# Two-layer diffusion backbone on one core: a rearranged opening, side products gathered over ten tiles, expert weights packed by partition

### What does this kernel compute?

```python
def ada_chunks(cvec, w, b):
    m = jax.nn.silu(cvec) @ w + b
    return jnp.split(m, ADA_CHUNKS, axis=-1)

def modulate(h, shift, scale):
    return h * (1 + scale) + shift

# in first_block, for each layer i
mx = [m[:, None, :] for m in ada_chunks(c, ada_w[i], ada_b[i])]
mc = ada_chunks(c_ctx, ada_w[i], ada_b[i])
hx = modulate(rms_norm(x, norm1_g[i]), mx[0], mx[1])
hc = modulate(rms_norm(ctx, norm1_g[i]), mc[0], mc[1])

def ec_moe(h, w_router, w_gate, w_up, w_down):
    ...
    xs = h[bidx, idx]
    hid = jax.nn.silu(jnp.einsum('becd,edf->becf', xs, w_gate)) * jnp.einsum('becd,edf->becf', xs, w_up)
    y = jnp.einsum('becf,efd->becd', hid, w_down) * gate.astype(h.dtype)[..., None]
    return jnp.zeros_like(h).at[bidx, idx].add(y)
```

### What does the change do?

It has four parts. The small vectors are laid out as columns on the host and come in two loads; behind them the same stage asks for the six tiles of input rows and the first three tiles of `ada_w`. The stages of conditioning and first norm become one, `opening`: squares, roots and scalings and the turns of the first two row tiles stand beside the four products, which accumulate in one bank. For this the two conditioning columns lie at another place of the 32 stationary columns for each tile of `ada_w`, so that each product falls on rows of its own, and one turn of four matmuls with 8 moving columns serves the four tiles. In the convolutions the ten side products of a half are treated in the same way: VectorE adds each bank to a row buffer, and one turn follows at the end. The weights of the experts are packed on the host, so that each partition of a load reads one piece of 16 KB in place of four pieces of 4 KB, and gate and up come in one load in place of two. The stage's GpSimd work (masks) is the same as before.

```diff
--- before.py
+++ after.py
...
     core.iota = core.sb(ctx, "iota", 2 * CAPX)
     core.zero = core.sb(ctx, "zero", 1)
     core.eps = core.sb(ctx, "eps", 1)
-    pieces, at = {}, 0
+    core.col0, at = {}, 0
     for name, _ in VECTORS:
-        n = int(np.prod(dram[name].shape)) // P
-        pieces[name] = (at, n)
-        at += n
-    groups = -(-at // P)
-    core.cols = core.sb(ctx, "cols", groups * P)
-    core.col0 = {name: first for name, (first, _) in pieces.items()}
+        core.col0[name] = at
+        at += int(np.prod(dram[name].shape)) // P
+    core.cols = core.sb(ctx, "cols", at)
     width = {n: int(np.prod(dram[n].shape)) for n in HEADED}
-    heads = core.sb(ctx, "heads", sum(width.values()))
+    core.heads = core.sb(ctx, "heads", sum(width.values()))
     core.head, first = {}, 0
     for n in HEADED:
-        core.head[n] = heads[:, first:first + width[n]]
+        core.head[n] = core.heads[:, first:first + width[n]]
         first += width[n]
     core.c2 = core.sb(ctx, "c2", KT, 2)
-    copies = []
-    for name, (first, n) in pieces.items():
-        source, done = flat_rows(dram[name]), 0
-        while done < n:
-            g, r = (first + done) // P, (first + done) % P
-            k = min(n - done, P - r)
-            copies.append((g, r, source[done:done + k, :]))
-            done += k
-    with ExitStack() as own:
-        rows = core.sb(own, "vector_rows", groups, P)
-        with core.stage("rows_loaded", "rows_blank", "made", "turned", "copied") as (
-                block, rows_loaded, rows_blank, made, turned, copied):
-            @block.sync
-            def _(sp):
-                sp.wait_ge(rows_blank, 1)
-                for g, r, source in copies:
-                    sp.dma_start(rows[r:r + source.shape[0], g, :], source).then_inc(rows_loaded, 16)
-                for n in HEADED:
-                    letters = " ".join("abcd"[:len(dram[n].shape)])
-                    source = dram[n].rearrange(f"{letters} -> ({letters})")
-                    sp.dma_start(core.head[n], source.partition_broadcast(P)).then_inc(rows_loaded, 16)
-                core.ring.feed(sp, None)
-
...
-                dve.memset(rows[:], 0.0).then_inc(rows_blank, 1)
...
-                dve.wait_ge(turned, 1)
-                dve.tensor_copy(core.cols[:], core.bank[0][:, 0:groups * P]).then_inc(copied, 1)
-
-            @block.tensor
-            def _(pe):
-                pe.wait_ge(made, 3)
-                pe.wait_ge(rows_loaded, 16 * (len(copies) + len(HEADED)))
-                for g in range(groups):
-                    last = pe.transpose(core.bank[0][:, g * P:(g + 1) * P], rows[:, g, :], core.ident[:])
-                last.then_inc(turned, 1)
-
-            @block.scalar
-            def _(act):
-                act.wait_ge(copied, 1)
-                for i, name in enumerate(("c", "c_ctx")):
-                    first = core.col0[name]
-                    act.activation(core.c2[:, :, i], core.cols[:, first:first + KT], ACT.Silu)
+
+
+def constants(core, X):
+
+    with core.stage("columns_loaded", "heads_loaded", "made") as (block, columns_loaded, heads_loaded, made):
+        @block.sync
+        def _(sp):
+            sp.dma_start(core.cols[:], core.dram["columns"]).then_inc(columns_loaded, 16)
+            sp.dma_start(core.heads[:], core.dram["headed"].partition_broadcast(P)).then_inc(heads_loaded, 16)
+            for t in range(TT):
+                sp.dma_start(X[:, t, :], input_rows(core, t)).then_inc(core.input_loaded[t // 2], 16)
+            core.ring.feed(sp, None)
+
+        @block.gpsimd
...
+        @block.scalar
+        def _(act):
+            act.wait_ge(columns_loaded, 16)
+            for i, name in enumerate(("c", "c_ctx")):
+                first = core.col0[name]
+                act.activation(core.c2[:, :, i], core.cols[:, first:first + KT], ACT.Silu)
+            act.wait_ge(heads_loaded, 16)
 
 
 def columns(core, name, index=0, count=KT):
@@ -334,22 +302,30 @@
 ADA_FIRST = 4
 
 
-def ada_multiply(core, pe, bank, name):
-
+def ada_multiply(core, pe, bank, name, lane=0, first=True, last=True):
 
     w = core.ring.view(name)
+    at = GROUP - 2 - 2 * lane
     for k in range(KT):
         group = slice(GROUP * (k % TILES), GROUP * (k % TILES) + GROUP)
-        last = pe.matmul(bank[group, :], core.c32[:, k, :], w[:, k, :], start=(k < TILES), stop=(k >= KT - TILES))
+        done = pe.matmul(bank[group, :], core.c32[:, k * GROUP + at:(k + 1) * GROUP + at], w[:, k, :], start=(first and k < TILES),
+                         stop=(last and k >= KT - TILES))
+    return done
+
+
+def ada_turn(core, pe, target, rows, tiles):
+
+    for c in range(4):
+        last = pe.matmul(target[:, c, :], rows[:, c * P:(c + 1) * P], core.ada_pick[:, 0:2 * tiles], start=True, stop=True)
     return last
 
 
-def ada_turn(core, pe, target, rows):
-
-
-    for c in range(4):
-        last = pe.matmul(target[:, 2 * c:2 * c + 2], rows[:, c * P:(c + 1) * P], core.ada_pick[:], start=True, stop=True)
-    return last
+def ada_columns(bank, tiles):
+    return bank[:, 0:8 * tiles].rearrange("p (c x) -> p c x", c=4)
+
+
+def ada_by_tile(bank, tiles):
+    return bank[:, 0:8 * tiles].rearrange("p (c j i) -> p j c i", c=4, i=2)
 
 
 def ada_bias(core, layer, first, last):
@@ -364,56 +340,6 @@
     return dve.scalar_tensor_tensor(out=core.factors[layer][:, n, :, :],
                                     in0=core.mods[layer][:, chunk * KT:(chunk + 1) * KT, :], scalar=1.0, in1=g,
                                     op0=ALU.add, op1=ALU.mult)
-
-
-def ada(core, X):
-
-
-    mod = core.mods[0]
-    with ExitStack() as own, core.stage("moved", "m", "turned", "laid") as (block, moved, m, turned, laid):
-        rows = core.sb(own, "ada_rows", ADA_FIRST, 512)
-
-        @block.sync
-        def _(sp):
-            core.ring.feed(sp, "ada0_0")
-            for t in range(TT):
-                sp.dma_start(X[:, t, :], input_rows(core, t)).then_inc(core.input_loaded[t // 2], 16)
-            core.ring.feed(sp, f"ada0_{ADA_FIRST - 1}")
-
-        @block.tensor
-        def _(pe):
-            def turn(j):
-
-                pe.wait_ge(moved, j + 1)
-                last = ada_turn(core, pe, core.bank[7][:, 8 * j:8 * j + 8], rows[:, j, :])
-                if j == ADA_FIRST - 1:
-                    last.then_inc(turned, 1)
-
-            pe.wait_ge(laid, 3)
-            for j in range(ADA_FIRST):
-                name = f"ada0_{j}"
-                core.ring.wait(pe, name)
-                ada_multiply(core, pe, core.bank[j], name).then_inc(core.ring.used_up(name), 1)
-                if j >= 1:
-                    turn(j - 1)
-            turn(ADA_FIRST - 1)
-
-        @block.vector
-        def _(dve):
-            dve.memset(core.c32[:], 0.0).then_inc(laid, 1)
-            dve.wait_ge(laid, 1)
-            dve.tensor_copy(core.c32[:, :, 0:2], core.c2[:]).then_inc(laid, 1)
-            dve.tensor_reduce(core.ada_pick[:], core.ident[:].rearrange("p (q i) -> p i q", i=GROUP)[:, 0:2, :], AX.X,
-                              ALU.add).then_inc(laid, 1)
-            for j in range(ADA_FIRST):
-                core.ring.done(dve, f"ada0_{j}")
-                dve.tensor_copy(rows[:, j, :], core.bank[j][:]).then_inc(moved, 1)
-            dve.wait_ge(turned, 1)
-            n = 4 * ADA_FIRST
-            dve.tensor_tensor(mod[:, 0:n, :], core.bank[7][:, 0:2 * n].rearrange("p (c i) -> p c i", i=2),
-                              ada_bias(core, 0, 0, n), ALU.add).then_inc(m, 1)
-            dve.wait_ge(m, 1)
-            ada_factor(core, dve, 0, 0)
 
 
 class Renorm:
@@ -671,13 +597,91 @@
         pe.wait_ge(self.sem["moved_on_vector"], self.first(g + 1))
 
 
-def norm_rows(core, X, groups, sources, hT, factor, shift, xn, last_load, gain_source=None, loaded_before=None):
+def opening(core, own, X, last_load):
+
+    mod = core.mods[0]
+    hT = core.sb(own, "hT", KT, T)
+    groups = [[t, t + 1] for t in range(0, TT, 2)]
+    n_first = 4 * ADA_FIRST
+    with ExitStack() as inner, core.stage("laid", "rows_moved", "rows_turned", "biased", "factored", *Renorm.PRE) as (
+            block, laid, rows_moved, rows_turned, biased, factored, *sems):
+        rows = core.sb(inner, "ada_rows", 512)
+        xn = core.sb(inner, "xn", TT, D)
+        junk = core.sb(inner, "squares", D)
+        products, by_column = core.bank[4], core.bank[5]
+
+        def ready(engine, g, q):
+            engine.wait_ge(core.input_loaded[g], 16 * len(groups[g]))
+
+        steps = Renorm(core, inner, sems, groups, lambda t: X[:, t, :], ready,
+                       lambda g, q, i: core.bank[4 * (g % 2) + 2 * q + i], junk[:], lambda g, q, t: xn[:, t, :],
+                       lambda t: hT[:, :, tile_cols(t)], lambda t: core.factor[:, 0, :, int(t < TC)],
+                       lambda t: mod[:, 0:KT, int(t < TC)])
+
+        @block.sync
+        def _(sp):
+            core.ring.feed(sp, last_load)
+
+        @block.tensor
```

(226 more changed lines are left out.)

37 lines of the change are left out of this document (removed).

### What did one profiled run look like?

The page is one execution under the profiler, slowest core; times in us unless marked ns, Lnnn a source line. Parts: engine busy times, 40 slices in busy tenths (PEclk is TensorE's granted clock), DMA queues, the critical chain, the costliest instruction groups (busy, mean ns, idle before and its releaser), DMA issues. The chain is left out here.

```text
span 4243.2 us, 67900 instructions
## 1 busy us (share of the span) xinstructions
PE 3813.8 (90%) x28522; PEld 2510.3 (59%) x28522; DVE 2114.4 (50%) x4172; ACT 885.3 (21%) x2151; POOL 399.2 (9%) x506
## 2 busy tenths in 40 slices
PE   5988989895999987889899598887999999999998
PEld 3577557773344434475677343334358878558877
DVE  2777477655222215576646433334365445565455
ACT  2334234412000003151621100001221001441001
POOL 0023013200111110050600000000000000000000
PEclk9999999997999998999999799998999999999999
DMA  5510430026999981221411699995112222112221
GB/s 214 197 37 12 140 124 17 7 76 230 381 387 383 388 312 70 74 68 40 139 60 61 254 395 399 395 405 192 42 64 80 89 90 75 60 66 101 87 90 55
DMA packets 243980, 674.24 MB, mean 159 GB/s; under 512 B 16585, under 2 KB 30294, under 8 KB 243678
## 3 DMA queue, kind: packets, MB, share of 16 engines
q1 hardware_dynamic: 232270, 650.90, 41.0%
q0 software_dynamic: 9984, 16.78, 1.8%
q10 hardware_dynamic: 1424, 2.23, 0.1%
HBM read 652.85 MB, written 17.02 MB: 158 GB/s over the span
## 5 line engine op out<-in xcount | busy, mean ns | idle before, releaser
L3723 PE MATMUL bank<-weight_ring_extra_b,xs_b 128*32 128x512 f32 x2544 | 281.8, 593 | 8.2 <-DMA weight_ring_extra_b<-in_moe_w_up 8.2
L3723 PE MATMUL bank<-weight_ring,xs_b 128*32 128x512 f32 x1936 | 219.1, 602 | 18.0 <-DMA weight_ring<-in_moe_w_up 11.8
L3815 ACT ACTIVATE moe_silu_b<-bank 128x256 f32<-128x256 f32 x80 | 25.5, 383 | 968.6 <-PE bank L3723 968.6
L2832 PE MATMUL bank<-heads_out_b,swiglu_sums_b 128*128 128x256 f32 x1008 | 224.4, 379 | 0.0
L3826 DVE TENSOR_SCALAR xs_b<-bank,factor_b,mod_b 128x64 f32<-128x64 f32 (+1 forms) x384 | 95.5, 324 | 227.3 <-PE bank L3707 227.3
L2832 PEld LDWEIGHTS bank<-heads_out_b,swiglu_sums_b 128*128 128x128 f32 x1008 | 191.5, 190 | 26.0
L3723 PEld LDWEIGHTS bank<-weight_ring_extra_b,xs_b 128*32 128x32 f32 x2544 | 79.3, 110 | 184.4 <-issue 172.9
L3867 DVE TENSOR_TENSOR heads_out_b<-heads_out_b,bank 128x256 f32<-128x256 f32 x256 | 90.1, 414 | 176.1 <-PE bank L3760 176.1
L1743 POOL TENSOR_TENSOR d_level_b<-d_low_b,d_mask_b 128x256 f32<-128x256 f32 x144 | 116.0, 833 | 552.8 <-DVE d_far_b L2002 550.7
L3780 PE MATMUL bank<-weight_ring_extra_b,moe_hidT_b 128*32 128x256 f32 x2784 | 157.1, 383 | 10.5 <-DMA weight_ring_extra_b<-in_moe_w_down 9.0
L2216 PE MATMUL bank<-hT_b,token_block_sums_b 128*128 128x256 f32 x608 | 145.9, 395 | 15.7 <-DVE hT_b L2350 15.7
(11 more groups left out here) (621 smaller groups left out, 7781.1 us busy)
## 6 DMA issues: line engine op xcount, KB each, us to landing
weight_ring_extra_b<-in_moe_w_down SPq DMA_DIRECT2D x33, 2048.0 KB, 23.6
weight_ring_extra_b<-in_moe_w_gate SPq DMA_DIRECT2D x60, 1024.0 KB, 16.8
weight_ring_extra_b<-in_moe_w_up SPq DMA_DIRECT2D x60, 1024.0 KB, 19.0
weight_ring<-in_ada_w SPq DMA_DIRECT2D x24, 2048.0 KB, 12.4
weight_ring<-in_moe_w_gate SPq DMA_DIRECT2D x48, 1024.0 KB, 16.1
weight_ring<-in_moe_w_up SPq DMA_DIRECT2D x48, 1024.0 KB, 18.9
weight_ring<-in_moe_w_down SPq DMA_DIRECT2D x21, 2048.0 KB, 22.8
weight_ring<-in_ssd_w_in SPq DMA_DIRECT2D x12, 2048.0 KB, 8.4
```

What stands on the lines that cost most here:

```text
L2832: last = pe.matmul(out, lhs[:, k, :], rhs[:, k, :], start=(k == 0), stop=(k == HK - 1))
L3723: last = pe.matmul(in_bank(g)[lanes[c], :], xs[:, e % 2, kt, g * GROUP:(g + 1) * GROUP], w[:, k, :, c * COLS:(c + 1) * COLS], start=(kt == 0),
L3815: last = act.activation(sl[:, g, :], in_bank(g)[:, 0:COLS], ACT.Silu)
```

### What were the times without the change?

| what | value |
|---|---|
| time, median of 3 | 4234.56 us (4232.49 to 4241.36) |
| the profiled execution | 4245.05 us, span 4243.2 us |
| PE busy | 3813.8 us, 90% of the span |
| DVE busy | 2114.4 us, 50% |
| ACT busy | 885.3 us, 21% |
| POOL busy | 399.2 us, 9% |
| HBM read | 652.85 MB, 158 GB/s with what is written over the span |

### What was predicted before the run?

The prediction took transfers and then ScalarE's moves to bound the opening, PE the convolutions and first expert layer, transfers the second; 20 + 15 + 5 = 40 us off 4234.56 gave 4194 us, range 4174 to 4213.

### Did it help?

The edit saved 0.74% of the run time.

The changed kernel takes 4205.62 us, the median of four runs (4202.89 to 4206.61), beside 4233.6 us for the kernel before: a ratio of 0.9926 with a 95% interval of 0.9912 to 0.9941, so it is 31 us faster (25 to 37). Forecast were 40 us, of them 20 in the opening, 15 beside the convolutions and 5 in the experts.

The account below looks back on a forecast made before the run.

Parts of the forecast that it names:

- Opening: Start to the convolution's stage: early requests and row work beside the transfer start it near 48.5 us, 20 us less.
- the last tile lands at 33: Opening: input rows and four weight tiles, at 387 GB/s from about 3 us, need 30 us.
- From the last tile to the factors: Opening: multiplication, turn and factors take 5.6 us as before, giving 38.6.
- The 24 moves: Opening, behind the factors: ScalarE's moves at 0.355 us each take 8.5 us.
- the way to the next stage: Opening, after ScalarE's moves: 1.1 us to the next stage.
- Side products: Convolutions, where PE is the limit: two turns of twenty remain, 18 us removed, 15 us counted as gain.
- 18 us of turns: Convolutions: turns estimated at 20 us, bounded at 40; with two of twenty remaining, 18 us leave PE.
- VectorE's 20 additions: Convolutions: additions from a bank, where VectorE is busy 26 of 40 us, may hold PE up now and then.
- Experts: Expert layers: packed weights give nothing in the first; longer contiguous pieces give 5 us in the second.
- the first layer gains nothing: First expert layer: PE is busy 100 of 100 us, so packed weights give nothing.
- the second is bound by transfers: Second expert layer: PE is busy 86 of 100 us; its 201 MB, 505 us at 399 GB/s, are the limit.
- 1% was counted: Second expert layer: longer pieces may raise the transfer rate by 0 to 2%; 1% counted, 5 us.

### Why was the prediction right in direction and range, and wrong in a term?

The main cause of the measured 31 us is the opening, by the traces; by the runs of one part alone it and the expert weights cannot be told apart in size. Input rows and first weights are asked for from the first microseconds and the norm's row work lies beside the transfer, so that the convolution's stage starts at 51.05 us in place of 68.66: 17.6 us. Most of that comes from the row work: from the factors of the norm to the next stage it now takes 9.3 us in place of 24.3, while the last of the four weight tiles is multiplied only 3.8 us earlier (34.98 in place of 38.78). With the new opening as the only change the kernel took 4222.8 us, 14.4 us less (7 to 22). The second cause is the expert weights in pieces of 16 KB: alone they gave 4221.8 us, 14.8 us less (10 to 20), of which the second expert layer shows 10.5 us in that kernel's trace and 7.4 in the changed one's. The gathered side products gave nothing: alone 4232.9 beside 4236.0 us, a ratio of 0.9997 (0.9985 to 1.0009).

**Opening, forecast 20 us, measured 17.6.** The mechanism was right. (The forecast's terms add up to a start at 48.2 us; it said 48.5.) Forecast was that 11.5 MB flow at 387 GB/s from 3 us on and the last tile lands at 33; it was multiplied from 34.98. Three small things make the 2 us, none of them the rate of the stream. These windows of the changed kernel show 93 and 227 GB/s (last column) before the full rate comes, which is 1.0 MB in 6 us in place of 1.2, or 0.5 us:

```profile
0.00:3.00 3.00, 0.00 (x0) 0.00 (x0) 0.00 (x0) 1.28 (x1) 2.20 (x13) 1.00 0.34 93
3.00:6.00 3.00, 0.00 (x0) 0.00 (x0) 0.00 (x0) 0.31 (x2) 3.00 (x9) 1.00 0.85 227
6.00:9.00 3.00, 0.00 (x0) 0.00 (x0) 0.00 (x0) 0.00 (x0) 2.93 (x10) 1.00 1.02 407
```

Behind that 401 GB/s flowed until 18 us and 361 to 390 until 34. Up to 35 us 12.00 MB had been moved: the columns and heads (0.33 MB by their two loads), which stand ahead of the rows, were not in the sum, an estimated 0.9 us at 387 GB/s. The rest lies between the last bytes and the first matmul: in the last microsecond before it the rate was 93 GB/s.

```profile
DMA packets 6352, 12.00 MB, mean 343 GB/s; under 512 B 1232, under 2 KB 1488, under 8 KB 6352
```

From the last tile to the factors it took 6.8 us and not 5.6: the multiplication took 3.64 us in place of 3.29, and then PE stands for 0.81 us while VectorE copies the rows that it is to turn. Before the change it turned the tile before in that time, and its two turns of 8 records behind the last tile took 1.95 us, about as much as the one turn of 8 records now (1.87). The 24 moves took 8.48 us, as forecast (8.5), and the way to the next stage 0.8 in place of 1.1.

**Side products, forecast 15 us, measured about 1: the step that failed.** The forecast took 18 us of turns away from a PE that is always busy and let VectorE's 20 additions cost 3 us. The turns were priced nearly right: 15.2 us went. Before the change one of them delays the next matmul by 0.8 to 0.9 us from start to start, as in the second half's timeline:

```profile
482.60 0.95 PE L351 MATMUL bank<-ada_pick_b,side_rows_b 128*128 128x2 f32 x8
483.41 2.83 PE L1048 MATMUL bank<-conv_token_sums_b,weight_ring 128*128 128x384 f32 x8
```

Ten of them are 8.5 us in each half, and one of 0.9 is left. The 3 us for the additions are what failed: about 14 us came back. What was missed is that the addition is what now frees a product's bank, and VectorE executes it in its program's order, behind whatever stands there. In the first half the second addition stands behind the decay gates, and these wait for ScalarE's Exp and Ln. ScalarE comes to them only behind its move of a product that PE finishes at 83.5 us. PE's next product needs that bank. PE, VectorE and ScalarE of the changed kernel:

```profile
83.38 1.92 PE L311 MATMUL bank<-weight_ring,c_padded_b 128*32 128x512 f32 x16
91.14 7.55 PE L1059 MATMUL bank<-hT_b,weight_ring 128*128 128x384 f32 x16 [5.83 <-DVE side_rows_b L1380]
...
73.55 0.20 DVE L1581 TENSOR_SCALAR gate_x_b<-gate_x_b 128x96 f32<-128x96 f32 x1
87.40 0.26 DVE L1585 TENSOR_TENSOR gdn_step_b<-gate_x_b,gate_exp_b 128x96 f32<-128x96 f32 x1 [13.64 <-ACT gate_exp_b L1607]
...
90.40 1.48 DVE L1380 TENSOR_TENSOR side_rows_b<-side_rows_b,bank 128x512 f32<-128x512 f32 x2
...
83.49 0.49 ACT L1187 ACTIVATE conv_in_b<-bank 128x384 f32<-128x384 f32 x1 [4.61 <-PE bank L1038]
...
85.41 0.27 ACT L1605 ACTIVATE gate_exp_b<-gate_abs_b 128x96 f32<-128x96 f32 x1
```

VectorE stood still for 13.64 us, as it had before the change (14.11 us there, and PE did not wait), while the addition that PE needed was ready to be made: its product had been finished by 71.6 us. PE lost 5.8 us, and ran its next 16 records in 7.55 us where the same take 5.43 at the upper clock: 2.1 us more (from 92 to 100 us the granted clock was 0.78). With that one addition moved ahead of the gates the wait and the slow records were gone, and the stretch from the stage's start to the scan fell from 174.4 to 169.4 us, which shows the cause of this part.

A second, smaller return sits in four units of each half: the turn used to fill a gap in which VectorE makes `conv_in`. Now the gap is seen:

```profile
466.36 0.85 PE L1089 MATMUL bank<-conv_square_b,ones_b 128*32 128x385 f32 x8
467.74 2.85 PE L1059 MATMUL bank<-conv_token_sums_b,conv_weight_sums_b 128*128 128x384 f32 x8 [0.52 <-DVE conv_in_b L1271]
```

The sums agree with the stretches. Second half: 8.5 us of turns less 0.9 (the one turn left), 2.1 (four waits of 0.52) and 1.1 (a wait for `ada_w`) is 4.4, and 161.7 to 157.4 is 4.3. First half: 8.5 less 0.9, 2.1, 5.8, 2.1 and 0.7 (more waiting for `ada_w`) is 3.1 us lost, and 171.1 to 174.4 is 3.3 lost.

**Experts, forecast 5 us, measured 7.4 in the changed kernel.** That the first layer gains nothing was right: 530.2 us before and after, with PE busy in 100 of 100 us and no wait for a weight. That the second is bound by transfers was right too. The rate was mis-sized: 1% was counted, 5 us. The experts' matmuls themselves got 12.0 us shorter, 2.4%. In the middle of the layer the rate rose from 399 to 407 GB/s, 2%, and in a window of 50 us near the end of the stream from 409 to 426, 4%. The first row is that window of the kernel before, the second of the changed one:

```profile
DMA packets 5202, 20.43 MB, mean 409 GB/s; under 512 B 228, under 2 KB 228, under 8 KB 5197
...
DMA packets 1463, 21.32 MB, mean 426 GB/s; under 512 B 161, under 2 KB 161, under 8 KB 161
```

With the host's packing and the single load kept but the pieces cut to 4 KB again, the kernel took 4234.4 us beside 4236.0, so it is the length of the pieces. Whether it acts by the smaller number of packets itself or by the loads that are then in flight side by side was not separated. By the Trainium skill, "DMA: Bandwidth & Descriptors", section "Why small descriptors are slow (HBM only)", a packet bears some 3 cycles on top of one for each 32 bytes; an estimate from that page is 1.7% between 4 and 16 KB. The trace shows more than twice that in the window of 50 us, and the measurement decides. The same page, section "Where 436 GB/s comes from", states a ceiling of 435 GB/s for the 16 ports into SBUF and lets the HBM side bind such transfers at about 358; the trace's 426 lie just below the first and above the second, and the measurement decides here too.

A part of this gain goes back at once. At the start of the layer the first gather of tokens lands later, in the middle of the weights' stream. PE's longest wait for it, before and after:

```profile
PE bank L3707 <- DMA moe_tokens_b<-normed,slot_rows: 8.9, 1, 8.9
...
PE bank L3728 <- DMA moe_tokens_b<-normed,slot_rows: 13.4, 1, 13.4
```

From the router's first matmul to the experts' first it takes 38.3 us in place of 33.7, and the experts themselves 486.0 in place of 498.0: 12.0 less 4.6 is 7.4. With the packed weights as the only change the same stretch grew by 3.9 us (to 37.6), with one load of 4 KB pieces by 1.6 (to 35.3). From issue to landing the layer's first gathers take 7.7 us before and 11.1 after. Whether it is the longer packet ahead of each of the gather's or the larger number of loads in flight was not tried apart, and why packing alone shows 10.5 us and the changed kernel 7.4 stays open.

So the forecast of 40 us came out at 31, or 26 by the stretches of the traces: one term of 15 was nearly empty, and what the experts gave over their 5 made up for what the opening lacked of its 20, which is luck. That the kernel is faster has the reason that the prediction gave for its largest term. That the range held is owed to its width: its slow end, 4213 us, allowed for a gain of 22.

### What carries over to other kernels?

When work moves to another engine to relieve the bound one, ask which buffer that engine now frees, and read what stands before that instruction in its program: its share of busy time says nothing of a wait in front of it. Here VectorE was busy in about 30 of 40 us, and one addition queued behind a 13.6 us wait cost 7.9 us, nearly all of the 8.5 that ten removed turns had saved; one line moved brought 5 us back in that stretch. In an opening, ask for the long transfers first and lay beside them what does not need them: here the second gave the greater part. And for weights that stream from HBM at the limit, lay them out so that each partition reads one long piece.

### What did the runs show of the hardware that was not expected?

Pieces of 16 KB also changed how many loads are under way. In the second expert layer, from issue to landing a load of 2 MB took 23.6 us before and 41.5 after, at a higher rate, so by these figures some eight are in flight in place of four or five. SyncE's queue waited there for free slots for 416 us after (267.8 and 148.5 us), and for 39 us before, when the issuing itself held it up: a load of 1 MB in pieces of 4 KB kept the queue for some 2.5 us, one of 2 MB in pieces of 16 KB for 0.33. The rows of the changed kernel, then those of the kernel before:

```profile
SPq L168 <- PE bank L3744: 267.8, 61, 14.3
SPq L168 <- PE bank L3801: 148.5, 28, 8.6
2440.42 0.33 SPq L168 DMA_DIRECT2D weight_ring<-in_moe_down  x1
...
SPq L168 <- PE bank L3723: 38.8, 8, 16.8
2493.89 2.51 SPq L168 DMA_DIRECT2D mixedT_b<-in_moe_w_gate  x1
```

The lower clock of TensorE costs several us at places that differ between executions of the same code: the first scan took 211.2 us in the profiled execution of before, with 24.5 us at a granted clock of 0.51 (0.93 over the scan). In other kernels with the same scan it took 205.0 us at 0.96, 204.9 at 0.97 and 201.3 at 0.99. A comparison of two traces has to set such a stretch aside before it credits a change.
